# One fused block, D = 1024: the normed rows for the expert dots are loaded by two transfers a tile instead of four

## The diff under test

For each tile and half, one transfer writes all 128 partitions of `xr[:, t, j, :]`. Its source is the 64 rows in `x2` under an added outermost dimension of size 2 with step 0. Before, two transfers of 64 partitions each read the same rows. The waits for the loads count two completions of 16 instead of four. Bytes read, bytes written and their places stay as they were.

```diff
                 for j in range(2):
-                    for h in range(2):
-                        sp.dma_start(xr[HP * h:HP * (h + 1), t, j, :], x2_halves[NT * (n - 1) + t, j]).then_inc(xr_in[t], 16)
+                    src = x2_halves[NT * (n - 1) + t, j].unsqueeze(0).broadcast_to([2, HP, D])
+                    sp.dma_start(xr[:, t, j, :], src).then_inc(xr_in[t], 16)
...
-                dve.wait_ge(xr_in[0], 64 * n)
+                dve.wait_ge(xr_in[0], 32 * n)
...
-                    dve.wait_ge(xr_in[1], 64 * n)
+                    dve.wait_ge(xr_in[1], 32 * n)
```

## What the kernel has to compute

```python
x = x + merged @ w_out[l]
x = x + _peer(_rmsnorm(x, ffn_norm_w[l]), ...)

def _peer(xn, w_q, sub_keys, expert_u, expert_v):   # block by block of 128 tokens
    q = (xb @ w_q).reshape(T, H, 2, PEER_QDIM // 2)
    s = jnp.einsum('thpc,pnc->thpn', q, sub_keys)
    ...                                             # two rounds of top-16: idx, best_s
    g = jax.nn.softmax(best_s, axis=-1)
    u = expert_u[idx]
    v = expert_v[idx]
    act = jax.nn.gelu(jnp.einsum('thkd,td->thk', u, xb), approximate=False)
    return jnp.einsum('thk,thkd->td', g * act, v)
```

## The kernel as it stood

| | before |
|---|---|
| measured time, median of 3 (lowest to highest) | 3626.7 us (3618.85 to 3634.68) |
| span of the profiled execution | 3632.4 us |
| PE / DVE / ACT / POOL busy | 2841.3 / 2218.7 / 694.2 / 1164.0 us |
| mean granted TensorE clock | 0.883 |
| bytes moved by DMA | 1304.05 MB, mean 359 GB/s |
| software DMA queue (gathers) | 1078.00 MB, 72.4% of 16 engines' span |
| hardware DMA queue (weights, x2, xr) | 224.01 MB, 16.8% of 16 engines' span |
| chain that ended last | PE 47%, DMA 23%, DVE 22% |

### Its profile

One profiled execution on the slowest core, in us unless ns is written; L12 is line 12 of the kernel. 1 busy time (PEld: TensorE's weight loads), 2 busy tenths in 40 slices (PEclk: granted clock), 3 DMA queues, 4 the chain that ended last, 5 costly groups with the idle time before them and its releaser, 6 DMA issues.

```text
span 3632.4 us, 31956 instructions
## 1 busy us (share of the span) xinstructions
PE 2841.3 (78%) x11208; PEld 1447.1 (40%) x11208; DVE 2218.7 (61%) x5619; ACT 694.2 (19%) x1257; POOL 1164.0 (32%) x1036
## 2 busy tenths in 40 slices
PE   8889867799987867899988767899987645555555
PEld 3567632356644313446635213455544311111111
DVE  1231276875545896875555886775554996666665
ACT  2220113621111114521111114522111000000000
POOL 0000013443332343443323243343332355444442
PEclk9999987899998988999998879899999877777777
DMA  5324559999999999999999999999999889999998
GB/s 169 105 95 151 174 200 377 377 406 424 418 425 357 388 374 372 384 421 421 418 417 371 381 368 380 364 380 425 419 425 401 370 342 400 427 427 420 427 426 338
DMA packets 212016, 1304.05 MB, mean 359 GB/s; under 512 B 25216, under 2 KB 25744, under 8 KB 80272
## 3 DMA queue, kind: packets, MB, share of 16 engines
q0 software_dynamic: 148608, 1078.00, 72.4%
q1 hardware_dynamic: 63248, 224.01, 16.8%
HBM read 1288.28 MB, written 13.63 MB: 358 GB/s over the span
## 4 chain that ended last, share of the span: by engine, by line
PE 47%; DMA 23%; DVE 22%; ACT 5%; issue 4%; SPq 0%; POOL 0%; POOLq 0%; DVEq 0%; ACTq 0%
PE bank L681 13%; PE acc L930 12%; PE bank L667 10%; DMA rowbuf<-in_peer_uv,idx 10%; DMA kv<-in_peer_uv,idx 7%; DVE rowbuf L1608 7%; PE bank L890 4%; DVE arena L1484 2%; DVE diag L1618 2%; DMA x<-arena 2%; DMA W<-in_w_blocks 2%; DMA W<-in_peer_uv,idx 2%; DVE arena L1481 2%; PE bank L815 1%; DVE arena L1490 1%
## 5 line engine op out<-in xcount | busy, mean ns | idle before, releaser
L632 POOL DMA_INDIRECT rowbuf<-in_peer_uv,idx x884 | 1006.1, 1138 | 2224.9 <-PE acc L930 1560.6
L930 PE MATMUL acc<-rowbuf,diag 128*64 128x512 f32 x3536 | 1066.1, 700 | 413.9 <-DVE diag L1618 403.0
L1608 DVE CUSTOM_DVE_ANT_0 rowbuf<-rowbuf,xr 128x1024 f32<-128x1024 f32 x884 | 1060.1, 1222 | 304.5 <-DMA rowbuf<-in_peer_uv,idx 303.9
L930 PEld LDWEIGHTS acc<-rowbuf,diag 128*64 128x64 f32 x3536 | 257.1, 153 | 1031.3 <-DVE diag L1618 550.4
L1205 ACT ACTIVATE acts<-dots 128x2 f32<-128x2 f32 x512 | 104.1, 203 | 2265.2 <-DVE dots L1608 2185.5
L1618 DVE TENSOR_SCALAR diag<-consts,acts,gw 128x64 f32<-128x64 f32 x1024 | 287.2, 347 | 298.6 <-ACT acts L1205 137.1
L681 PE MATMUL bank<-xnT,W 128*128 128x256 f32 x1600 | 367.9, 386 | 0.0
L667 PE MATMUL bank<-W,xnT 128*128 128x512 f32 x736 | 338.4, 610 | 0.5 <-ACT kv L985 0.5
L681 PEld LDWEIGHTS bank<-xnT,W 128*128 128x128 f32 x1600 | 301.4, 192 | 87.7 <-issue 48.7
L681 PE MATMUL bank<-arena,W 128*128 128x256 f32 x1024 | 248.7, 402 | 61.3 <-DMA W<-in_w_blocks 60.2
L930 PE MATMUL acc<-kv,diag 128*64 128x512 f32 x440 | 191.7, 747 | 75.6 <-DVE diag L1618 75.6
(11 more groups left out here) (190 smaller groups left out, 2343.2 us busy)
## 6 DMA issues: line engine op xcount, KB each, us to landing
W<-in_w_blocks SPq DMA_DIRECT2D x360, 512.0 KB
rowbuf<-in_peer_uv,idx POOLq DMA_INDIRECT x884
xs<-in_x SPq DMA_DIRECT2D x16, 512.0 KB, 10.2
xr<-x SPq DMA_DIRECT2D x32, 256.0 KB
out_y<-xs SPq DMA_DIRECT2D x8, 512.0 KB
x<-arena SPq DMA_DIRECT2D x8, 512.0 KB, 25.7
out_y<-xr POOLq DMA_DIRECT2D x8, 512.0 KB, 18.0
xs<-memory SPq DMA_DIRECT2D x3, 1024.0 KB
```

The source lines that it names most:

```text
L632: pool.indirect_dma_start(rows[SLOT[g]], None, a["peer_uv"], bass.IndirectOffsetOnAxis(ap=idx[:, at // NB, at % NB:at % NB + 1], axis=0)). ...
L930: mm = pe.matmul(acc[HP * j:HP * (j + 1), h * HALF:(h + 1) * HALF], diag[:, c % DIAGS, j, :], v[:, D + h * HALF:D + (h + 1) * HALF], start ...
L1608: dve.tensor_tensor_reduce(out=u, in0=u, in1=xr[:, t, j, :], scale=1.0, scalar=0.0, op0=ALU.mult, op1=ALU.add, accum_out=dots[:, c % QS, j ...
```

## Timing with the edit

The kernel now needs 3.1% more time.

| | before | after |
|---|---|---|
| measured time, median of 5 (lowest to highest) | 3629.2 us (3618.85 to 3634.68) | 3742.3 us (3739.66 to 3744.44) |
| ratio, 95% interval | | 1.0314 (1.0302 to 1.0325) |
| span of the profiled execution | 3632.4 us | 3737.9 us |
| PE / DVE / ACT busy | 2841.3 / 2218.7 / 694.2 us | 2834.2 / 2218.8 / 694.2 us |
| bytes moved by DMA, mean rate | 1304.05 MB, 359 GB/s | 1304.05 MB, 349 GB/s |

The change costs 113 us. The compute engines do the same work in nearly the same busy time (TensorE's differs by 7 us of 2840), and the same bytes are moved. What is new is waiting.

The account below looks back on a forecast made before the run. Where the change acts, TensorE was taken to wait for transfers, with DMA engines 90% busy or more. Added waits of 103 us less 5 saved, about 98 us, gave 3725 us, 8 times in 10 between 3650 and 3775.

Parts of the forecast that it names:

- That a transfer is dealt out by its outermost dimension: On the xr loads: two outermost entries instead of 64 put all of a transfer on two of 16 DMA engines; chance 0.85.
- The engine time: For a tile's 1.05 MB of xr loads: 19.6 us on two engines against 2.5 us on sixteen, 17 us more.
- The busy DMA engines: From the first gathers on, the DMA engines are 90% busy or more, so bytes are dear too.
- Tile 0's loads, in front of weight blocks that TensorE waits for,: Delay falls into the wait for WQ blocks: 51 us over three steps, about 10 us in the first.
- Tile 1's loads, in front of gathers,: Gathers are held up: the full 17 us in the last step, about half in the other three, 25 us.
- The issues saved: On the SyncE queue, two issues of 0.60 us fewer a tile; four steps give back at most 5 us.
- The other side: Rival for the xr loads: spread over all sixteen engines as before, only issues go, 3622 us; within 0.5% had chance 0.12.

## Looking back

### Why the prediction was right

The main cause of the 113 us: the two transfers of a tile run on two of the 16 DMA engines, and the weight blocks and gathers that need these two wait. The traces show stretches of a DMA share of 0.13 at 53 GB/s, with TensorE idle, behind each load of tile 0. With sixteen entries in the source's outermost dimension, also repeated with a step of 0, the DMA share is 0.99 in the same window of step 1 in which it was 0.13, and the time is that of before (3623.5 us against 3627.5). With two entries that repeat nothing, the time was 3743.8 us against 3742.3 with the change.

- **That a transfer is dealt out by its outermost dimension** was an assumption without a row of before, and it held at all three sizes tried: two entries gave 53 GB/s, four gave 105 GB/s, sixteen went with a full DMA share. The Trainium skill, "DMA: Bandwidth & Descriptors", section "Rules for kernel authors", has it that an outermost dimension of c below 16, such as a leading zero-stride broadcast, confines a DMA to at most c engines; the traces agree. The changed kernel's own table of issues doesn't show it: it lists half the issues at twice the size.
- **The engine time** was put at 19.6 us a tile on two engines against 2.5 on sixteen, from the rate of one engine (427 GB/s over 16). The rate held where nothing else ran on the two: 53 GB/s. Beside gathers a load took far longer, about 72 us in the last step against at most 24 before, and yet the delay there was 16.3 us: it fits the engine time taken and not the time that the load itself needs.
- **The busy DMA engines** were read from the page as 90% or more from the first gathers on; three of these slices stand at 80 to 90%, and the sum doesn't hang on it.
- **Tile 0's loads, in front of weight blocks that TensorE waits for,** were put at 61 us (10 in the first step, 17 in each other). Its wait for the blocks grew by 14.4, 17.1, 14.9 and 25.4 us, 71.8 in all, and with tile 0's loads alone changed the kernel took 76 us more. Two terms were too small. In the first step, put at 10 us, TensorE hadn't waited at all before: it now waited 14.4 us, and the granted clock fell from 1.00 to 0.50 in it, so that the next 64 matmuls took 16.1 us against 13.8 for 64 at the full clock. In the last step, put at 17 us, the wait grew from 9.2 to 34.6 us; the block took 42.7 us to land against 17.0, more than the 17 us that the engine time explains. Why it is 8 us more there is open.
- **Tile 1's loads, in front of gathers,** were put at 42 us: 17 where nothing but gathers is left, and about half of that in the other steps. Measured 38 us as the difference of the kernels with both tiles and with tile 0 alone changed, and 36.9 from the issue times in the traces of before and after: 16.3 us in the last step, and 1.7, 12.2 and 6.7 in the others. The first of these steps costs next to nothing where 8 us were put; the three together come to 20.6 us of 25.
- **The issues saved** were put at 5 us at most. The queue needs 1.06 us a tile for them instead of 2.37, and with sixteen entries, which has this saving and no cost, the kernel came out 4 us under before with an interval of the ratio (0.9978 to 1.0005) that includes 1. The saving is seen on the queue and not shown in the time.
- **The other side**, that the load is spread as before and only issues go, was put at 3622 us. It is what the kernel with sixteen entries did, 3623.5 us; the shape of the access pattern alone decides between the two.

The total, 3742 us against 3725 predicted, is 17 us higher. Of this, 2.5 us is the kernel before, 3629.2 us in the five runs where the forecast started from 3626.7. Tile 0's loads cost some 15 us more than put, most of it in the two steps named above; tile 1's cost 4 us less, and the 5 us for the issues didn't show.

### What to carry to other kernels

Before two transfers are joined into one, look at the outermost dimension of the source of the new one (only that one was varied here; the destination had its 128 partitions outermost each time): with 2 entries there the transfer ran on 2 engines of 16, and the bytes, packets and issues in the page all looked fine or better. The load itself wasn't waited for; what lost was everything that needs these engines next, weight blocks in the same queue first (76 us of 113) and gathers in another (38 us). A short window in which the DMA share is a small multiple of 0.0625 while the engines idle is the sign to look for.

### What the runs showed of the hardware

- The two-engine stretch isn't one piece. Behind tile 0's loads in step 2 of the changed kernel the DMA share went 0.40, 0.84, 0.41, 0.13 in windows of 6 us from 1130 us on: in between, transfers on the other engines ran again. With the load and the blocks behind it the delay grew by 19.6 us (25.1 to 44.7), near the 17 us of the engine time. What sets this order is open.
- The price isn't in proportion to the time that the engines need. Against the kernel before, four entries in the outermost dimension (four engines) add 7.3 us of engine time a tile and cost 80 us in all; two entries add another 9.8 us a tile and cost only 33 us more. In the last step four cost nearly as much as two: 18.4 and 25.4 us of added wait behind tile 0's loads, 15.8 and 16.3 us behind tile 1's. That wasn't expected, and no run here explains it.
- One transfer of 512 KB to 128 partitions, with sixteen entries in the outermost dimension of its source, cost no measurably different time from two of 256 KB to 64 partitions: ratio 0.9992 (0.9978 to 1.0005) with the issues cut from 32 to 16.
- A load on two engines slows the gathers beside it more than the rate shows. Behind tile 1's loads in the last step the gathers in 48 us gave VectorE about half the work (16.5 us busy where it was 30.8) while the rate fell only from 427 GB/s to 363 and 372.
